# At most three, later two, gathers in flight on GpSimd's DMA queue

## What was changed

The buffers, the gathers and their order stay. From the ninth gather on, GpSimd waits, besides for `values_done`, until gather g - 3 has arrived, and from g = 22 on until gather g - 2 has. A gather adds 16 to its semaphore when it has arrived, and the wait asks for all of them. The last two gathers, in halves, share one such wait ahead of the first half, for gather 28.

```diff
+AHEAD, AHEAD_LATE, CLOSE_UP = 3, 2, 22
...
+            def in_step(g):
+
+                before = g - (AHEAD_LATE if g >= CLOSE_UP else AHEAD)
+                if g >= SLOTS:
+                    pool.wait_ge(uv_in[before % SLOTS], 16 * (before // SLOTS + 1))
+
             for g in range(GATHERS - LATE):
                 if g % TK == 0:
                     pool.wait_ge(s["experts_ready"], g // TK + 1)
@@ -322,10 +329,12 @@
                     pool.wait_ge(s["values_done"], g - SLOTS + 1)
                 else:
                     pool.wait_ge(s["pq_full"], g // (SLOTS // 2) + 1)
+                in_step(g)
                 gather(m[f"uv{g % SLOTS}"][:], io["uv"], m["expert"][:, g:g + 1], uv_in[g % SLOTS])
 
             halves = io["uv"].rearrange("e (w d) -> (e w) d", w=2)
             pool.wait_ge(s["late_experts_ready"], 1)
+            in_step(GATHERS - LATE)
             for w in range(2):
```

## The computation

```python
D_MODEL, SEQ, PLE_DIM = 1024, 256, 256
PEER_HEADS, PEER_N_KEYS, PEER_KEY_DIM, PEER_TOPK = 8, 128, 256, 16     # 16384 experts

def peer_ffn(h, w_q, sub_keys, u_tab, v_tab):
    q = (ht @ w_q).reshape(T, PEER_HEADS, 2, PEER_KEY_DIM // 2)
    s_half = jnp.einsum('thpd,hpnd->thpn', q, sub_keys)
    top_s, top_i = lax.top_k(s_half, PEER_TOPK)
    cand_s = top_s[:, :, 0, :, None] + top_s[:, :, 1, None, :]
    cand_i = top_i[:, :, 0, :, None] * PEER_N_KEYS + top_i[:, :, 1, None, :]
    best_s, best_pos = lax.top_k(cand_s, PEER_TOPK)
    experts = jnp.take_along_axis(cand_i, best_pos, axis=-1)
    gates = jax.nn.softmax(best_s, axis=-1)
    ...
        a = jnp.einsum('td,ted->te', xc, u_tab[ec])
        w = gc * jax.nn.gelu(a, approximate=False)
        return jnp.einsum('te,ted->td', w, v_tab[ec])

h   = layer_norm(alpha * x + mix)
r   = alpha * h + peer_ffn(h, ...)
ple = jax.nn.sigmoid(r @ w_ple_gate + b_ple_gate) * (p @ w_ple_proj)
x   = layer_norm(r + ple)
```

## Baseline

| | us |
|---|---|
| time, median of 3 (lowest to highest) | 253.86 (253.17 to 255.01) |
| time of the profiled execution | 253.61 |
| span of its slowest core, core 6 | 251.5 |
| spans of the 8 cores | 248.9 to 251.5 |
| VectorE busy | 81.6 |
| GpSimd busy | 41.8 |
| TensorE matmuls busy | 146.9 |

### One profiled run, no edit

The page is one execution under the profiler, slowest core; times in us unless marked ns, Lnnn a source line. Parts: engine busy times, 40 slices in busy tenths (PEclk is TensorE's granted clock), DMA queues, the critical chain, the costliest instruction groups (busy, mean ns, idle before and its releaser), DMA issues.

```text
span 251.5 us, 2998 instructions; the slowest of 8 cores (248.9 to 251.5 us)
## 1 busy us (share of the span) xinstructions
PE 146.9 (58%) x1235; PEld 65.6 (26%) x1235; DVE 81.6 (32%) x246; ACT 41.0 (16%) x109; POOL 41.8 (17%) x45
## 2 busy tenths in 40 slices
PE   0999999999969374586461035333333333333772
PEld 0763448446635121333120000000000000000231
DVE  1003013000321010205704896444445433546303
ACT  2033023004082120102021030000000000000321
POOL 0000000000000000000173027424434221680000
PEclk9997999999999886579555555555555555555596
DMA  6999999999999999999999999999999999999950
GB/s 158 250 343 327 335 327 341 339 344 334 307 324 324 331 326 345 343 328 337 323 331 324 347 332 337 328 330 349 335 336 339 339 298 324 345 319 309 331 180 23
DMA packets 11397, 78.88 MB, mean 314 GB/s; under 512 B 1268, under 2 KB 1396, under 8 KB 4340
## 3 DMA queue, kind: packets, MB, share of 16 engines
q1 hardware_dynamic: 5480, 41.47, 50.6%
q0 software_dynamic: 5904, 37.23, 44.4%
HBM read 78.56 MB, written 0.13 MB: 313 GB/s over the span
## 4 chain that ended last, share of the span: by engine, by line
DMA 45%; PE 30%; DVE 9%; another core or an unknown queue 4%; POOL 3%; issue 3%; ACT 1%; SPq 1%; POOLq 1%
DMA uv<-uv_dram,expert 22%; DMA subk<-subk_dram 13%; PE bank L349 12%; DMA w_ple_proj<-w_ple_proj_dram 8%; PE bank L362 5%; PE bank L377 4%; POOL uv L314 2%; DMA w_ckv<-w_ckv_dram 2%; PE bank L547 2%; PE bank L383 1%; PE bank L430 1%; PE bank L438 1%; PE bank L367 1%; SPq L282 1%
## 5 line engine op out<-in xcount | busy, mean ns | idle before, releaser
L547 PE MATMUL bank<-uv,w_diag 128*32 128x256 f32 x256 | 34.6, 633 | 68.4 <-DVE w_diag L851 68.3
L314 POOL DMA_INDIRECT uv<-uv_dram,expert x30 | 32.7, 1089 | 177.2 <-DVE expert L825 124.6
L859 DVE SCALAR_TENSOR_TENSOR uv<-uv,h_rep 128x1024 f32<-128x1024 f32 x32 | 39.1, 1224 | 42.5 <-DMA uv<-uv_dram,expert 42.0
L547 PEld LDWEIGHTS bank<-uv,w_diag 128*32 128x32 f32 x256 | 6.5, 140 | 96.5 <-DVE w_diag L851 96.5
L666 ACT ACTIVATE act_gelu<-act 128x1 f32<-128x1 f32 x32 | 6.5, 203 | 81.0 <-DVE uv L859 81.0
L362 PE MATMUL bank<-pwq,hT 128*32 128x256 f32 x128 | 12.5, 542 | 6.4 <-DMA pwq<-pwq_dram 6.4
L349 PE MATMUL bank<-w_k,xT 128*128 128x512 f32 x32 | 15.7, 654 | 0.0
L377 PE MATMUL bank<-w_ckv,xT 128*128 128x288 f32 x32 | 10.5, 501 | 6.3 <-DMA w_ckv<-w_ckv_dram 6.3
L349 PE MATMUL bank<-w_v,xT 128*128 128x512 f32 x32 | 13.9, 592 | 0.0
L377 PEld LDWEIGHTS bank<-w_ckv,xT 128*128 128x128 f32 x32 | 7.6, 242 | 8.8 <-issue 6.3
L851 DVE TENSOR_SCALAR w_diag<-consts,act_gelu,gates 128x32 f32<-128x32 f32 x32 | 9.5, 298 | 0.1
(11 more groups left out here) (205 smaller groups left out, 155.5 us busy)
## 6 DMA issues: line engine op xcount, KB each, us to landing
w_gate<-w_gate_dram SPq DMA_DIRECT2D x2, 4096.0 KB, 40.1
pwq<-pwq_dram SPq DMA_DIRECT2D x8, 1024.0 KB, 29.1
w_br<-w_br_dram SPq DMA_DIRECT2D x2, 2048.0 KB, 26.9
w_out<-w_out_dram SPq DMA_DIRECT2D x4, 1024.0 KB, 24.8
w_ple_gate<-w_ple_gate_dram POOLq DMA_DIRECT2D x5, 512.0 KB, 17.4
w_k<-w_k_dram SPq DMA_DIRECT2D x2, 1024.0 KB, 12.1
w_q<-w_q_dram SPq DMA_DIRECT2D x1, 2048.0 KB, 17.9
w_cq<-w_cq_dram SPq DMA_DIRECT2D x1, 2048.0 KB, 23.4
```

Of the source, the lines that this page charges most:

```text
L314: pool.indirect_dma_start(out=dst, out_offset=None, in_=table, in_offset=bass.IndirectOffsetOnAxis(ap=index, axis=0)).then_inc(arrived, 16)
L547: last = nc.tensor.matmul(tile(7, c, 0, DQ), m["w_diag"][:, g % WE, :], m[f"uv{g % SLOTS}"][:, D + c * DQ:D + (c + 1) * DQ], start=(g == 0 ...
L859: nc.vector.scalar_tensor_tensor(out=u, in0=u, scalar=1.0, in1=m["h_rep"][:], op0=ALU.mult, op1=ALU.mult, accum_out=m["act"][:, g:g + 1]). ...
```

## On the chip

The edit cost 4.0% of the run time.

| | before | after |
|---|---|---|
| time, median of 10 runs (lowest to highest), us | 254.05 (253.17 to 255.01) | 264.3 (262.88 to 266.49) |
| ratio to before, 95% interval | | 1.040 (1.037 to 1.044) |
| spans of the 8 cores, us | 248.9 to 251.5 | 258.9 to 262.6 |

A forecast was written before the change was run, and what follows sets the result against it. The prediction took the DMA engines to bound the kernel from 150 us on and to stay full under the cap. 253.86 - 0.8 (engines in step) + 0.5 (refill) gave about 253.6 us, range 249.8 to 258.0 us.

The forecast's parts named there:

- what bounds the stage: From 150 us on the DMA engines are busy nearly without pause, about 340 GB/s; a gather takes about 3.1 us.
- the term for the refill: Two in flight: 1.9 us left for the transfer's start; 0.05 us for each issue from the 23rd on, 0.5 us.
- The way to the slower side: Start-up of 2.5 us plus engine skew leaves about 0.5 us of hole per late issue: 258.5 us; slower by over 1%, 0.28.
- three in flight as free: Three queued gathers, about 9.4 us of transfers, keep the engines full if the next descriptors are ready; no cost counted.
- the gain from engines in step: In the last 11 us, engines finishing together give back at most 2.4 us; 0.8 us counted as gain.

## Looking back

### Why the prediction was wrong

The prediction was 253.6 us, no change beyond 1%; measured were 264.3 us against 254.05 us, 4.0% slower (3.7 to 4.4%), outside its range.

**The main cause.** The change turns a queue that was always full into a closed loop: GpSimd issues only after an older gather has landed. From the last packet of that gather to the first of the new one 3.1 us pass (read from a kernel with one gather in flight: 0.34 us until the landing is seen, 0.74 us until the issue starts, 1.30 us of issue, 0.71 us to the first packet), and a single engine stands empty for 3.7 us. With two in flight only one gather, 3.1 us of transfer, is left to cover that, so the engines run empty. In the kernel after, on one core, gathers 22 to 29 took 3.98 instead of 3.29 us each, and the engines were empty for 4.1 us of that stage instead of 0.1 us, 0.5 us a gather. With three in flight to the end the kernel took 257.5 us, with two throughout 272.0 us, with one 337.2 us. With the issue coming 2.3 us later behind a landing it took 270.6 us with three in flight and about 292.5 us with two, so it is the turnaround that costs and not the count alone.

**Right: what bounds the stage.** The DMA engines do bound it, a gather takes about 3.1 us of them, and no work was removed or added. The same second wait on a gather that has always landed left the time at 254.2 us (ratio 0.999), so GpSimd's instruction costs nothing by itself where it never has to hold.

**Wrong: the term for the refill.** The prediction reckoned 0.3 us of wake-up and 0.94 us of issue, left 1.9 us for the start of the transfer and booked 0.05 us for each issue from the 23rd on, 0.5 us in all. This is the step that failed. The wake-up and the issue were read from rows where another wait released GpSimd and the queue was full. Behind the new wait they take 0.74 and 1.30 us, and another 0.34 us go by before the landing is seen at all. With the 0.71 us of the start the whole is 3.1 us, so no margin was left, and for a single engine 0.6 us were missing. In place of 0.5 us the runs show 8.0 us: measured on one core, gathers 22 to 29 take 5.6 us more in all, and the halves behind them, whose issue waits in the same loop, another 2.4 us. The way to the slower side that the prediction named was this mechanism; its price of 0.5 us a gather and 258.5 us was too small.

**Missing: slower packets.** The prediction held a hole to cost only its own length. The first sixteen packets of a gather after an empty queue took 667 ns and the next 377 ns, against 309 ns once it ran; with two in flight throughout the first took 863 ns. In the kernel after, they took 830 ns with two in flight, but the later packets were faster than in the full queue, and the net was 0.14 us a gather. The 5.4 us by which GpSimd's packets grew over the kernel are thus not the restart in the main: 3.3 us of them lie where three are in flight and the first packet is as fast as before (395 ns). Why packets are slower there stays open. It is more than variation: three in flight to the end took 113.2 to 114.3 us of packets on the eight cores, the kernel before 110.4 to 111.7 us, and one with a second wait that never holds 110.7 to 113.0 us.

**Wrong: three in flight as free.** By the turnaround alone it should be: 6.2 us of transfers cover 3.1 us. Yet three to the end cost 1.1% (0.4 to 1.8%), and the stage with three in flight cost 2.4 us on one core of the kernel after. Once settled it is nearly free: gathers 15 to 28 took 3.18 us each with three to the end, 3.15 us before (mean of eight cores). The loss stands at the entrance, gathers 9 to 14, 1.7 us on the mean of the cores. There the first wait for all 16 engines meets a queue in which they are 4.8 us apart; the DMA share falls to 0.35, 0.75 and 0.73 in three windows of 1 us, until the last engine is in and the next gather is issued. That this is the whole of the 1.7 us isn't shown.

**Small: the gain from engines in step.** The prediction set 0.8 us for engines that finish together. They do finish closer together. For one gather of 22 to 29 the first and the last of the 16 engines end 0.9 us apart, before 6.5 us (core 7). Before, the last 5.1 us ahead of the landing of `w_ple_proj` (240 to 245.1 us, core 6) held 0.80 + 0.76 + 0.39 + 0.15 + 0.04 = 2.1 us of work; after, the last 4.9 us (251 to 255.9, core 7) held 1.01 + 0.92 + 0.93 + 0.61 + 0.06 = 3.5 us. The windows of core 7 of the kernel after, whose last two columns are the DMA share and GB/s:

```profile
251.00:252.00 1.00, 0.91 (x20) 0.34 (x16) 0.00 (x0) 0.00 (x0) 0.00 (x0) 1.00 1.01 336
252.00:253.00 1.00, 0.53 (x8) 0.05 (x7) 0.00 (x0) 0.00 (x0) 0.00 (x0) 1.00 0.92 352
253.00:254.00 1.00, 0.58 (x8) 0.16 (x8) 0.00 (x0) 0.00 (x0) 0.00 (x0) 1.00 0.93 381
254.00:255.00 1.00, 0.38 (x12) 0.16 (x8) 0.00 (x0) 0.85 (x2) 0.00 (x0) 1.00 0.61 250
255.00:256.00 1.00, 0.37 (x12) 0.05 (x8) 0.00 (x0) 0.99 (x2) 0.00 (x0) 1.00 0.06 25
```

The empty part ahead of the landing fell from 2.9 to 1.4 us, 1.5 us less, against 11 us lost ahead of it. Whether the last transfer came sooner by it wasn't isolated.

**Still open.** With one in flight a gather and its turnaround take 6.65 us. If a loop of two gathers took no longer, that would be 3.33 us a gather; two in flight took 3.82, a loop of 7.64 us. Of the 1.0 us between, the packets of a gather account for 0.43 us (3.37 instead of 2.94 us). What the rest is, the spread of engines that wait for the slowest of 16 or the load of the other cores, no run separates.

### What to carry to other kernels

Before a cap is put on transfers in flight, compare two times: what the transfers that remain in flight keep the engines busy for, and the whole turnaround, from last bytes to first bytes, measured on a loop that has run empty and not on one whose queue is full. When the first isn't clearly longer the rate falls. Look at the stage in which the cap first holds by itself: a full queue lets the engines drift apart, and the first wait for all of them pays for it. And a cap by "matmuls done" may be one tighter than it looks, where the consumer of one item is issued behind the arrival of the next.

### What the hardware showed beyond that

- A packet of 8 KB takes 309 ns once under way when every core has one gather in flight, 16 x 8192 B / 309 ns = 424 GB/s a core; with the queues of all eight cores full it averages 390 ns and the core moves 336 GB/s. An engine at a DMA share of 1.00 can therefore still move 20% less than it did at the same share in the other kernel.
- Behind a full queue the 16 engines end one and the same gather 4.9 to 6.5 us apart on one core, 3.9 to 4.3 us on the mean of eight; with a wait for the landing three gathers back it is 1.1 to 1.5 us.
- The first packets of a gather after an empty queue take 667 ns (one in flight) to 863 ns (two). The Trainium skill, "DMA: Bandwidth & Descriptors", section "Latency and other measured facts", gives an access to HBM as 0.2 us on average and up to 2 us at high load; that would suit a first packet with its latency uncovered, but no run here separates it.
- GpSimd starts its issue 0.72 us after the new wait, the second ahead of a gather, has cleared. Where this second wait was for the matmuls the issue followed them by 0.8 us (206.51 to 207.32 us), and where the first of two waits held it, by 0.3 us (192.29 to 192.60 us, in the kernel whose second wait never holds). By these rows it is the place of the wait that counts, and not what it waits for. The issue took 1.30 us where a landing released it and mostly 0.94 us otherwise; why is open.
